# Stores of the up passes move from the sync engine's queue to ScalarE's queue

## What was changed

`store` leaves the sync engine's program. ScalarE issues it, for the product of the step before, between the high copy of the next tile and the wait for TensorE's product. The last store of a pass follows the last gelu. The sync engine's waits for its loads are as before.

```diff
             def products(l, f):
...
-                def store(i, sl):
-                    sp.wait_ge(s["xgelu_done"], i * SLOTS + (q * PK + sl + 1))
-                    sp.dma_start(to[bass.ds(i * (SLOTS * P * PASS) + sl * P * PASS, P * PASS), :]
-                                 .rearrange("(p t) o -> p (t o)", t=PASS), hX[:, sl, :]).then_inc(hx_out[sl], 16)
...
                 with sp.Fori(1, meet) as i:
                     for sl in range(SLOTS):
                         load(i, sl, 0, some_plain(l, f))
-                        store(i - 1, sl)
...
                     for sl in range(SLOTS):
                         load(meet, sl, WQ_TILES + meet * (part - SLOTS))
-                        store(meet - 1, sl)
                 with sp.Fori(meet + some_plain(l, f), PK // SLOTS) as i:
                     for sl in range(SLOTS):
                         load(i, sl, WQ_TILES, some_plain(l, f))
-                        store(i - 1, sl)
-                for sl in range(SLOTS):
-                    store(PK // SLOTS - 1, sl)
...
+                    to = hx[(f - fb) // 2]
+
+                    def store(i, c):
+                        act.wait_ge(s["xgelu_done"], i * SLOTS + (xb + c + 1))
+                        act.dma_start(to[bass.ds(i * (SLOTS * P * PASS) + c * P * PASS, P * PASS), :]
+                                      .rearrange("(p t) o -> p (t o)", t=PASS), hX[:, c, :]).then_inc(hx_out[c], 16)
+
                     def step_gathered(i, c, queried, first=False, last=False):
                         if not last:
                             high_gathered(i, c + 1, queried, first)
+                        if c:
+                            store(i, c - 1)
+                        elif not first:
+                            store(i - 1, SLOTS - 1)
                         act.wait_ge(s["xhu_done"], i * SLOTS + (xb + c + 1))
...
                     for c in range(SLOTS):
                         step_gathered(PK // SLOTS - 1, c, WQ_TILES, last=(c == SLOTS - 1))
+                    store(PK // SLOTS - 1, SLOTS - 1)
                     if f + 4 < NB:
                         high_of_h()
```

More of the change, by code:

```diff
@@ L480, in products @@
                 base, q = tally["tiles"], tally.setdefault("products", 0)
-                to = hx[(f - first_block(l)) // 2]
                 meet = queries_at(l, f)
```

## What the kernel has to compute

```python
def peer_ffn(h, wq, subkeys, u_tab, v_tab):          # h [T, 1024]
    q = (hb @ wq).reshape(128, 8, 2, 128)
    s = jnp.einsum('thpd,hpnd->thpn', q, subkeys)
    top_s, top_i = lax.top_k(s, 16)
    ...                                              # best 16 of the 256 pairs: idx, g = softmax(best_s)
    a = gelu(jnp.einsum('td,thkd->thk', hb, u_tab[idx]))
    return jnp.einsum('thk,thkd->td', g * a, v_tab[idx])
```

## Where the time went without the edit

| | |
|---|---|
| median of three runs | 4920.58 us (4918.87 to 4921.91) |
| profiled execution | 4920.41 us, span 4918.8 us |
| busy: TensorE / VectorE / ScalarE / GpSimd | 93% / 64% / 31% / 37% |
| granted TensorE clock, mean | 0.971 of full |
| stores `hx<-arena` | 384 of 128 KB |
| loads `ring<-in_experts`, 512 KB | 384 |

### Profiler output for the unedited kernel

How to read it: one execution, slowest core, us unless ns; L and a number is a source line. 1 busy time by engine, 2 the same in 40 slices (tenths; PEclk the granted TensorE clock), 3 DMA queues, 4 the chain that set the end, 5 groups by cost and what they waited for, 6 DMA issues and landing times.

```text
span 4918.8 us, 75651 instructions
## 1 busy us (share of the span) xinstructions
PE 4551.1 (93%) x25798; PEld 3845.8 (78%) x25798; DVE 3129.7 (64%) x6247; ACT 1532.8 (31%) x2757; POOL 1839.7 (37%) x1918
## 2 busy tenths in 40 slices
PE   8889889999999986999999977899999978999997
PEld 5659778999999875666666565788899977888886
DVE  2664554767558876666666647545575775777777
ACT  2233441444422234000000033333253454233232
POOL 1110220000157767777776301022000045766742
PEclk9999999999999999999999997899999999999999
DMA  4331122656659982999999832212475734999997
GB/s 162 103 120 52 39 69 105 199 195 207 203 195 397 383 326 83 389 386 390 394 403 399 312 111 72 75 59 67 147 220 167 226 126 142 360 358 356 359 360 261
DMA packets 316700, 1103.74 MB, mean 224 GB/s; under 512 B 59393, under 2 KB 108673, under 8 KB 267873
## 3 DMA queue, kind: packets, MB, share of 16 engines
q1 hardware_dynamic: 165024, 648.09, 37.1%
q0 software_dynamic: 151488, 453.35, 24.6%
HBM read 1037.13 MB, written 62.03 MB: 223 GB/s over the span
## 4 chain that ended last, share of the span: by engine, by line
PE 75%; DVE 7%; issue 6%; POOL 5%; ACT 4%; DMA 2%; POOLq 1%; ACTq 0%; DVEq 0%; PEldq 0%; SPq 0%
PE PS L1352 18%; PE PS L1277 15%; PE PS L1361 9%; PE PS L1376 7%; PE PS L1222 6%; PE PS L939 3%; PE PS L937 3%; POOL arena L671 3%; PE PS L1180 3%; DMA arena<-in_experts,arena 2%; PE PS L1019 2%; PE PS L1259 1%; POOL arena L677 1%; PE PS L998 1%; PE PS L1076 1%
## 5 line engine op out<-in xcount | busy, mean ns | idle before, releaser
L671 POOL DMA_INDIRECT arena<-hx,arena x768 | 820.5, 1068 | 603.2 <-POOLq L406 331.6
L1277 PE MATMUL PS<-hS,wS 128*128 128x256 f32 x7680 | 958.5, 286 | 33.3 <-ACT wS L1677 21.1
L1277 PEld LDWEIGHTS PS<-hS,wS 128*128 128x128 f32 x7680 | 938.5, 193 | 43.8 <-issue 18.7
L1352 PE MATMUL PS<-hS,ring 128*128 128x256 f32 x4096 | 927.3, 380 | 9.6 <-POOLq L406 8.9
L1352 PEld LDWEIGHTS PS<-hS,ring 128*128 128x128 f32 x4096 | 778.7, 190 | 173.3 <-issue 60.3
L2471 DVE SCALAR_TENSOR_TENSOR PS<-arena,PS 128x1024 f32<-128x1024 f32 x462 | 593.6, 1285 | 109.6 <-DMA arena<-in_experts,arena 96.8
L677 POOL DMA_INDIRECT arena<-in_experts,arena x465 | 465.4, 1001 | 330.9 <-DVE PS L2471 217.0
L2501 DVE TENSOR_TENSOR wS<-ring,wS 128x1024 fp32r<-128x1024 f32 x320 | 391.7, 1224 | 294.7 <-ACT wS L1677 240.0
L2471 DVE SCALAR_TENSOR_TENSOR PS<-spare,arena,PS 128x1024 f32<-128x1024 f32 x300 | 386.1, 1287 | 145.3 <-DMA spare<-in_experts,arena 132.1
L1361 PE MATMUL PS<-ring,arena 128*128 128x512 f32 x1024 | 460.2, 592 | 0.0
L1795 ACT ACTIVATE arena<-PS 128x256 f32<-128x256 f32 x256 | 98.7, 386 | 1131.7 <-PE PS L1352 1131.7
(11 more groups left out here) (331 smaller groups left out, 6437.1 us busy)
## 6 DMA issues: line engine op xcount, KB each, us to landing
ring<-in_experts SPq DMA_DIRECT2D x256, 1024.0 KB
ring<-in_experts SPq DMA_DIRECT2D x384, 512.0 KB
ring<-in_wcat SPq DMA_DIRECT2D x80, 1024.0 KB
hx<-arena SPq DMA_DIRECT2D x384, 128.0 KB
ring<-in_wq SPq DMA_DIRECT2D x40, 1024.0 KB
arena<-in_rpb POOLq DMA_DIRECT2D x96, 128.0 KB, 2.6
arena<-hx,arena POOLq DMA_INDIRECT x768, 6.5
arena<-xs POOLq DMA_DIRECT2D x20, 512.0 KB, 7.7
```

What stands on the lines that cost most here:

```text
L671: pool.indirect_dma_start(out=aX[n][:, k:k + 1], out_offset=None, in_=src, in_offset=bass.IndirectOffsetOnAxis(ap=at[:, k:k + 1], axis=0)) ...
L1277: mm = pe.matmul(bank[6 + c % 2][:, 0:PASS], u[:, k, :], hS[:, h, k, :], start=(part == 0 and k == 0), stop=(part == 2 and k == KD - 1))
L1352: mm = pe.matmul(bank[c % 2][:, 0:PASS], u[:, k, :], hS[:, 0, k, :].bitcast(F32), start=(k == 0), stop=(k == KD - 1))
```

## Expected

The prediction took TensorE to set the pace in the up passes. From 4920.6 us it took 1.0 us at the layer 0 border and added 0.35 us for the last store, expecting 4920 us, 4914 to 4926 us in 8 cases of 10.

## Measured

Run time stayed within half a per cent, up by 0.23%.

The kernel with the change takes 4934.09 us (median of 21 runs, 4927.23 to 4941.17), the one before 4922.68 us (21 runs, 4916.23 to 4929.56). The ratio is 1.0023, with a 95% interval of 1.0017 to 1.003: slower by 11.4 us, outside the range that was given.

The account below looks back on a forecast made before the run.

Parts of the forecast that it names:

- at the one border between two passes of layer 0: Next pass's four loads, issued at 1321.50 us behind the last gelu, could go out earlier, giving back 1.0 us at most.
- The sum: Whole kernel: 4920.6 us, less 1.0 us at the layer 0 border, plus 0.35 us for the last store.
- steady steps cost nothing: Up passes: a 0.35 us store issue fits ScalarE's 1.55 us idle gap per step, so 384 stores add nothing.
- The mechanism that was named for a slower kernel: Steady steps: an issue of say 2 us exceeds 1.55 us slack, giving 5090 us; slower by over 0.2% had chance 0.07.
- the border between the passes of layer 0 gives back about 0.65 us: Layer 0 border: VectorE's low part, ending at 1325.29 us, replaces the load as limit; 1.0 us gain at most, less 0.35 us.
- The store ahead of ScalarE's split: Layer 0 border: the last store, issued before ScalarE's 1.90 us split, takes back 0.35 us of the gain.
- the pass with full DMA engines may move by 3 us either way: Pass from 1475 to 1725 us, DMA share 1.03: three queues instead of two may share engines otherwise, 3 us either way.

## Review

### Why the prediction was wrong

The change made the kernel slower by 11.4 us (4922.68 to 4934.09 us, ratio 1.0023). The prediction was 4920 us, with a range of 4914 to 4926 us, and it gave slower by over 0.2% a chance of 0.07.

**The main cause.** At the end of the last up pass of each layer the sync engine copies 1 MB of activations (`hS`) for the next stage. The last 128 KB store of the pass used to stand in its program ahead of this copy and, by its wait for the last gelu, to hold the copy back. With the store gone to ScalarE, the copy is issued 0.42 us ahead of the store. The 128 KB store then shares the DMA engines with a copy already running: in layer 1 its packets take 3.17 us instead of 0.52 us, and they start 1.67 us after the issue instead of 0.83 us. GpSimd waits for that landing before TensorE, ScalarE, VectorE and GpSimd may go on together (the meeting), so the next stage starts 7.17 us after the start of the last gelu instead of 3.62 us. Four kernels show it by their times; the kernel before, timed beside three of them, took 4923.68 us. With this one store of each layer back on the sync engine and 382 left on ScalarE the kernel took 4923.62 us. With this one store of each layer alone moved to ScalarE it took 4933.17 us. With all stores on ScalarE and one added wait, which holds the copy until the last gelu, it took 4923.24 us. With all stores on the sync engine, but the copy issued ahead of the last one, it took 4932.13 us beside 4924.49 us of the kernel before; there the store's packets came behind those of the copy instead of among them, so the order costs with either kind of sharing.

**The failed step: that the order of the sync queue matters "at the one border between two passes of layer 0".** The prediction asked what the loads gain when the stores leave their queue, and looked at the loads alone. The same program also issues the copy at the end of the last pass of each layer. What the lost order costs there was put at nothing, with no reason given; it was 3.57 us of TensorE's time in layer 0 and, with what followed from it, 6.0 us in layer 1 (2.34 + 2.16 + 1.51). The sum also started from 4920.6 us, the median of three runs; that of 21 runs is 4922.68 us, which is about 2 us of the miss and not a matter of mechanism.

**How 3.5 us became 11.4 us.** It happens once per layer. Behind the pass comes a stage that builds the gates (512 matmuls), then the dense stage. In layer 0 TensorE's gap from the last product to the first gate matmul grew from 10.49 to 14.06 us. In layer 1 it grew from 7.63 to 9.97 us, less than the meeting was late, because in the kernel before ScalarE waited there for the copy, until 3992.73 us, and TensorE for ScalarE. But GpSimd starts its 64 gathers at the same meeting, 3.5 us late, and is as long as TensorE in this stage: before, ScalarE released the dense stage with 0.72 us of idle time on TensorE; after, GpSimd released it with 2.88 us. About 1.2 us of this is that GpSimd started later by that much more than TensorE did; GpSimd's gathers also took 101.3 instead of 100.0 us. They took 98.9 to 100.8 us in the four kernels without the loss and 101.3 to 103.2 us in the three with it; why is open. Behind that idle time the first 32 matmuls of the dense stage took 8.68 instead of 7.17 us. Both repeat: in the three kernels where the copy was issued ahead of the store the idle time was 2.88, 5.49 and 2.88 us and the 32 matmuls took 8.68 to 9.96 us, and in the four others it was 0.72 to 1.63 us and they took 7.17 us. The four terms are 9.6 us of the 10.5 us between the two profiles. The clock explains the last of them. Windows over the end of the gates and over these matmuls, of the kernel after (the eighth number, behind the busy times, is the granted clock):

```profile
4093.00:4103.30 10.30, 7.01 (x57) 6.31 (x55) 5.73 (x12) 7.32 (x19) 6.38 (x6) 1.00 0.01 0
4106.20:4114.90 8.70, 8.67 (x33) 7.40 (x34) 3.20 (x4) 2.80 (x4) 6.37 (x8) 0.82 0.08 18
```

In the kernel before the same matmuls ran at full clock:

```profile
4096.60:4103.80 7.20, 7.18 (x33) 6.35 (x34) 3.23 (x4) 2.80 (x4) 5.71 (x6) 1.00 0.09 22
```

The mean of 0.82 is a mixture of the two levels, 2.4 and 1.2 GHz: the trace's clock record is at half for 3.4 us, from 4105.9 to 4109.3 us, after TensorE had sat idle since 4103.35 us, and at full before and behind it.

**That steady steps cost nothing: right.** The issue on ScalarE took 0.34 us in a gap of 1.55 us, and TensorE stayed busy for 100.00 of 100 us between 1130 and 1230 us. The mechanism that was named for a slower kernel, an issue longer than that gap, did not occur.

**That the border between the passes of layer 0 gives back about 0.65 us: right in its cause, too large in its size.** ScalarE's first high copy of the next pass was held by VectorE's low part and no longer by the load, as foreseen, but TensorE's idle time fell only from 6.84 to 6.47 us, by 0.37 us. The store ahead of ScalarE's split was counted with its 0.35 us; the split started 0.56 us later behind the last gelu (0.85 us instead of 0.29 us). The gain was real, in a sum that lacked the largest term.

**That the pass with full DMA engines may move by 3 us either way: nothing was left of it.** Inside the pass the matmuls ran up to 3.8 us behind those of the kernel before (at 1570 us, where the clock record falls to half for 3.4 us), and at its end, at 1808 us, they were within 0.15 us.

The Trainium skill, page "DMA: Bandwidth & Descriptors", section "Queues, rings and completion order", says that each DMA engine takes turns between the queues that have work for it, packet by packet. The trace agrees: from the store's first packet in layer 1 (3993.78 us) until the copy's last had started (3996.03 us), 80 packets of the copy and 81 of the store started. Both transfers have 128 packets, and although the store has an eighth of the bytes, it ends with the copy, at 3996.95 and 3996.68 us in layer 1 and at 1818.68 and 1818.50 us in layer 0. The same page of the Trainium skill, section "Issuing engines are not separate DMA queues", says that issuing from several engines saves only the time of issuing. The runs agree: with the order repaired, 384 stores in a second queue gave 4923.24 us beside 4923.68 us.

### What to carry to other kernels

When a transfer leaves a queue, its wait leaves too. List everything that is issued behind it in that queue's program, up to the end of the stage, and ask what may now overtake it; here a large copy overtook, by 0.42 us, a small store that all engines then wait for. Issue what a meeting waits for ahead of large transfers that are needed later, and where two queues are used, keep that order with a wait. One wait for the last gelu ahead of the copy brought 4934 us back to 4923 us, with the copy issued only 0.04 us behind the store; holding the copy until the stores had landed enforces the order and took 4924.14 us. A mean over a long stage hides such a place, so read the last 10 us of every stage that the change touches.

### What the runs showed of the hardware

- A transfer of 128 packets of 1 KB has its packets moved in 0.52 us when its first packet is ahead of a copy's, also when the copy comes 0.36 us later from the other queue, and in 3.17 us when the copy's first packet is 0.95 us ahead.
- The first packet of a store came 0.83 us behind its issue on the sync engine and 0.84 us on ScalarE, but 1.67 us behind it when a 1 MB copy had been issued 0.42 us before in the other queue. So a transfer can be held up before its first packet by one of another queue.
- In the same queue, issued 0.55 us behind the copy, the store had its first packet 3.15 us after the issue, when the first DMA engine had finished its share of the copy, and took 1.03 us.
- In layer 1 a meeting that came 3.5 us late was followed by another 3.7 us (2.16 + 1.51) some 105 us later, as idle time until GpSimd came to the next meeting and as TensorE's clock behind it. In layer 0 GpSimd already came last to that next meeting in the kernel before (idle time of TensorE there 8.91 us, after the change 8.82 us), and nothing was added.
